# Weight stream of a streaming encoder: one-chunk loads against loads of one, two and four chunks with rows up to 32 KB

## The edit

The 124 chunks are loaded in 49 transfers: 22 of four chunks, 9 of two and 18 of one. A transfer fills neighbouring slots of the ring and never wraps around its end. In memory the chunks of one transfer are laid out so that each partition's part of it is one contiguous row: 32 KB for four chunks, 16 KB for two, 8 KB for one. A transfer is issued when all the slots that it fills are free, and a consumer of any of its chunks waits until the whole transfer has landed. The order of the stream, the ring, the gathers and all the arithmetic are the same. Singles stand at chunks 88 to 95, which are loaded where layer 0 ends, and at 106 to 115 (pooling, output, `Q0` and keys of layer 1).

```diff
@@ -10,6 +10,7 @@
 
 
 
+import itertools
 import numpy as np
 import concourse.bass as bass
 from concourse import mybir
@@ -81,6 +82,16 @@
 BATCH = {v: b for b, vectors in enumerate(BATCHES) for v in vectors}
 STREAM = [(l,) + c for l in range(DEPTH) for c in ORDER[l]]
 PLACE = {c: n for n, c in enumerate(STREAM)}
+
+SIZES = [2, 2, 4, 4, 2] + [4, 4, 4, 2] * 5 + [4] + [1] * 8 + [2] + [4] * 2 + [1] * 10 + [4] * 2
+TRANSFERS = list(zip(itertools.accumulate(SIZES, initial=0), SIZES))
+LANDS_WITH = {n: first for first, count in TRANSFERS for n in range(first, first + count)}
+assert sum(SIZES) == len(STREAM) and all(first % RING + count <= RING for first, count in TRANSFERS)
+
+
+def landings(first):
+
+    return sum(1 for f, _ in TRANSFERS if f <= first and f % RING == first % RING)
 W_CHUNKS = [c for c in STREAM if c[1] in ("w", "ada")]
 W_ORDER = {c: i for i, c in enumerate(W_CHUNKS)}
 
@@ -252,7 +263,8 @@
 
         def wait_chunk(eng, chunk):
 
-            eng.wait_ge(ring_full[PLACE[chunk] % RING], 16 * (PLACE[chunk] // RING + 1))
+            first = LANDS_WITH[PLACE[chunk]]
+            eng.wait_ge(ring_full[first % RING], 16 * landings(first))
 
 
 
@@ -334,17 +346,19 @@
 
         @block.sync
         def _(sp):
-            for n, chunk in enumerate(STREAM):
-                if n >= RING:
-
-                    old = STREAM[n - RING]
+            for first, count in TRANSFERS:
+                for old in STREAM[first - RING:first - RING + count] if first >= RING else ():
+
                     if old[1] == "pool":
                         sp.wait_ge(pool_mm, old[0] + 1)
                     elif old[1] == "keys":
                         sp.wait_ge(score_mm, 2 * (old[0] + 1))
                     else:
                         sp.wait_ge(w_mm, W_ORDER[old] + 1)
-                sp.dma_start(ring[:, n % RING, :], weights[n]).then_inc(ring_full[n % RING], 16)
+                at_ = first % RING
+                sp.dma_start(ring[:, at_:at_ + count, :].rearrange("p c n -> p (c n)"),
+                             weights[first * P * CHUNK:(first + count) * P * CHUNK].rearrange("(p n) -> p n", p=P)
+                             ).then_inc(ring_full[at_], 16)
             sp.wait_ge(ln_ready, DEPTH)
             sp.dma_start(rows_in, rows_dram[:, :]).then_inc(rows_given, 16)
             sp.wait_ge(fin_ready, 1)
@@ -1123,7 +1137,7 @@
     def given(name, shape):
         return nc.dram_tensor(name, shape, F32, kind="ExternalInput").ap()
     args = [given("in_inputs", [P, NINPUT]), given("in_rows", [4, 512]),
-            given("in_weights", [len(STREAM), P, CHUNK]),
+            given("in_weights", [len(STREAM) * P * CHUNK]),
             [given(f"in_experts{l}", [EXPERTS, 2 * D]) for l in range(DEPTH)],
             nc.dram_tensor("out_x", [P, 256], F32, kind="ExternalOutput").ap()]
     build(nc, *args)
@@ -1166,6 +1180,7 @@
         else:
             g, i = at
             weights[n] = pair_of_rows(np.concatenate(group_columns(l, g), axis=1), i)
+    weights = np.concatenate([weights[first:first + count].transpose(1, 0, 2).reshape(-1) for first, count in TRANSFERS])
     vectors = [columns(v[l]) if v is not conv_w else
                np.asarray(v[l]).reshape(TAPS, KD, P).transpose(2, 1, 0).reshape(P, TAPS * KD)
                for l in range(DEPTH)
```

## The computation

```python
for l in range(DEPTH):                       # 2
    mod = silu(c) @ ada_w[l] + ada_b[l]      # 1024 x 6144
    h = rmsnorm(x, norm1_g[l]) * (1 + sc1) + sh1
    z = h @ w_in[l] + b_in[l]                # 1024 x 5120
    conv = silu(layernorm(causal_conv31(za * sigmoid(zb)))) @ w_conv_out[l]
    pool = (grouped trailing means over 2, 4, 8, 16 frames, minus the frame) @ pool_w[l] * pool_scale[l]
    x = x + g1 * ((sigmoid(ga) * conv + sigmoid(gb) * pool) @ w_out[l] + b_out[l])
    h = rmsnorm(x, norm2_g[l]) * (1 + sc2) + sh2
    q = h @ peer_wq[l]                       # 1024 x 2048, 8 heads, two halves each
    expert, gw = top 16 of (top 16 of q.keys1) x (top 16 of q.keys2), softmax
    x = x + g2 * sum_k gw * gelu(u_tab[expert] . h) * v_tab[expert]
out = rmsnorm(x, final_g)
```

## The kernel as it stood

| what | value |
|---|---|
| time, median of 3 runs | 699.24 us (697.36 to 699.82) |
| time of the profiled execution | 698.88 us |
| its span, slowest core (all cores) | 697.1 us (692.3 to 697.1) |
| TensorE busy | 456.9 us, 66% of the span |
| VectorE busy | 269.4 us, 39% |
| moved by DMA | 230.15 MB, mean 330 GB/s |
| mean granted TensorE clock, cores 0 to 7 | 0.741 to 0.762 |

### Profiler output for the unedited kernel

One profiled execution on the slowest core, in us unless ns is written; L12 is line 12 of the kernel. 1 busy time (PEld: TensorE's weight loads), 2 busy tenths in 40 slices (PEclk: granted clock), 3 DMA queues, 4 the chain that ended last, 5 costly groups with the idle time before them and its releaser, 6 DMA issues.

```text
span 697.1 us, 6989 instructions; the slowest of 8 cores (692.3 to 697.1 us)
## 1 busy us (share of the span) xinstructions
PE 456.9 (66%) x2514; PEld 164.6 (24%) x2514; DVE 269.4 (39%) x585; ACT 132.2 (19%) x437; POOL 114.7 (16%) x147
## 2 busy tenths in 40 slices
PE   1579986775942646766666655667796463875675
PEld 0224422221431211211211211112233221331221
DVE  1024990213377222322232423332384356434343
ACT  3001132302011111111111211222126112222222
POOL 1000051000021211222212312310013003223220
PEclk9769997688865666676766997999998766587555
DMA  8999999999999999999999999999999999999993
GB/s 270 345 341 339 346 323 346 337 338 346 334 335 338 336 336 340 345 334 333 337 331 342 344 343 333 334 341 330 301 342 340 336 334 344 339 334 331 329 339 139
DMA packets 31865, 230.15 MB, mean 330 GB/s; under 512 B 3540, under 2 KB 3668, under 8 KB 4056
## 3 DMA queue, kind: packets, MB, share of 16 engines
q1 hardware_dynamic: 18008, 130.17, 54.9%
q0 software_dynamic: 13680, 98.57, 42.2%
q10 hardware_dynamic: 144, 0.97, 0.5%
HBM read 229.57 MB, written 0.13 MB: 330 GB/s over the span
## 4 chain that ended last, share of the span: by engine, by line
DMA 64%; PE 22%; DVE 6%; ACT 3%; issue 3%; SPq 1%; DVEq 1%; POOL 0%; ACTq 0%
DMA gather<-in_experts,idx 45%; DMA ring<-in_weights 19%; PE ps L940 13%; PE ps L1108 4%; DVE product L843 2%; PE ps L901 1%; PE ps L955 1%; SPq L347 1%; PE ps L1087 1%; PE ps L1028 1%; ACT wz L574 1%; ACT rows_sb L483 1%; ACT acts L567 0%; POOL gather L423 0%; DVE red L622 0%
## 5 line engine op out<-in xcount | busy, mean ns | idle before, releaser
L843 DVE SCALAR_TENSOR_TENSOR product<-gather,ps 128x1024 f32<-128x1024 f32 x94 | 114.8, 1221 | 239.0 <-DMA gather<-in_experts,idx 236.6
L1108 PE MATMUL ps<-gather,wz 128*32 128x256 f32 (+1 forms) x504 | 121.1, 695 | 122.3 <-ACT wz L574 122.3
L940 PE MATMUL ps<-ring,gather 128*32 128x256 f32 (+2 forms) x768 | 151.3, 569 | 26.9 <-DMA ring<-in_weights 15.0
L423 POOL DMA_INDIRECT gather<-in_experts,idx x93 | 87.8, 944 | 396.9 <-PE ps L1108 251.7
L1087 PE MATMUL ps<-h_rows,sel 128*128 128x512 f32 x188 | 91.6, 580 | 0.0
L940 PEld LDWEIGHTS ps<-ring,gather 128*32 128x32 f32 (+2 forms) x768 | 53.0, 145 | 115.3 <-issue 85.8
L901 PE MATMUL ps<-ring,c_act 128*32 128x256 f32 x768 | 66.1, 481 | 14.6 <-DMA ring<-in_weights 14.6
L567 ACT ACTIVATE acts<-dots 128x1 f32<-128x1 f32 x94 | 19.1, 203 | 295.4 <-DVE product L843 295.4
L1108 PEld LDWEIGHTS ps<-gather,wz 128*32 128x32 f32 (+1 forms) x504 | 20.7, 147 | 175.1 <-ACT wz L574 173.1
L1087 PEld LDWEIGHTS ps<-h_rows,sel 128*128 128x128 f32 x188 | 38.4, 253 | 80.3 <-issue 45.3
L483 ACT ACTIVATE rows_sb<-ps 128x512 f32<-128x512 f32 (+2 forms) x21 | 12.3, 586 | 157.8 <-PE ps L940 154.1
(11 more groups left out here) (138 smaller groups left out, 219.3 us busy)
## 6 DMA issues: line engine op xcount, KB each, us to landing
ring<-in_weights SPq DMA_DIRECT2D x124, 1024.0 KB, 32.7
gather<-in_experts,idx POOLq DMA_INDIRECT x93, 21.8
inputs<-in_inputs ACTq DMA_DIRECT2D x1, 951.0 KB, 9.9
out_x<-gather SPq DMA_DIRECT2D x1, 128.0 KB, 1.8
gather<-in_experts,idx_single POOLq DMA_INDIRECT x2, 16.5
product<-in_rows SPq DMA_DIRECT2D x1, 8.0 KB
```

Source lines behind the costliest of these rows:

```text
L423: pool.indirect_dma_start(gather[:, n % GBUF, :], None, experts[l][:, :], bass.IndirectOffsetOnAxis(ap=idx[:, half, pair:pair + 1], axis=0 ...
L843: dve.scalar_tensor_tensor(product[:, 0, :].rearrange("p (b n) -> p b n", b=2), gather[:, n % GBUF, 0:D].rearrange("p (b n) -> p b n", b=2 ...
L940: last = pe.matmul(ps[part * count:(part + 1) * count, bank, 0:width], src[:, k, at_:at_ + count], ring[:, slot, w:w + width], start=(k == 0),
L1108: last = pe.matmul(ps[q * s:(q + 1) * s, V_BANK, 0:width], wz[:, n % NWZ, 63 - col:63 - col + s], gather[:, n % GBUF, D + q * width:D + (q ...
```

## Measured

Run time went up by 1.7%.

The changed kernel takes 710.04 us, median of 4 runs (709.26 to 710.92), beside 698.3 us (696.96 to 699.82) for the kernel before, timed with it: a ratio of 1.0173, 95% interval 1.0157 to 1.0189. The prediction was 695 us, range 685 to 704. The change made the kernel 12 us slower.

A forecast was written before the change was run, and what follows sets the result against it. The prediction took the DMA engines to bound the kernel, busy 0.98 to 1.00 of every stretch shown. It summed 699.2 minus 6 (rate) plus 1.5 (running dry) to about 695 us, range 685 to 704.

The forecast's parts named there:

- Both terms of its sum: For the whole kernel: the DMA rate, 4 to 8 us less, and the time the engines run dry, 0 to 3 us more.
- the 0 to 3 us that it allowed: Time the DMA engines run dry where the layers meet and at the routing of layer 0: 0 to 3 us.
- the 4 to 8 us that it took off for fewer packets: Weight loads: fewer packets with 32 KB rows save an estimated 1 to 2% of the weights' 383 us.
- a load is held for three chunks at most: Weight queue: a group waits up to three chunks of about 3.1 us; median landing after 32.7 us keeps it mostly filled.
- The later first gather: Routing of layer 0: first gather near 210 instead of 203.5 us, covered by queued weights, costing nothing at the end.
- the single loads there: Where the layers meet, shortest issue to landing 8.7 us: single loads remain; with layer 0's routing, 0 to 3 us allowed.
- The strongest way to the other side: Larger rows bring no rate or hold up gathers; engines idle 7 us around 205 and 500 us: 706 us; slower 0.16.

## Review

### Why the prediction was wrong

The kernel is bound by its DMA engines until the last gathers have landed: 230.15 MB at about 339 GB/s while they are busy. Its time is the packets' time plus the time in which the engines have nothing to do. The prediction said so, and that step holds. Both terms of its sum were wrong: the engines ran dry for longer than the 0 to 3 us that it allowed, and the 4 to 8 us that it took off for fewer packets didn't come.

**The main cause: the engines run dry twice because loads are held for a group of slots.** In the changed kernel the slowest core lost 9.3 us between 200 and 220 us and 5.3 us around 510 us, together 14.6, and the time rose by 12 us. Over all eight cores the mean span grew by 11.1 us, while the mean time of all packets stayed at 680 us; so in this trace the loss is dry time. With four chunks (64 to 67) loaded singly the first hole closed and the kernel took 703.92 us; with ten others (96 to 105) loaded singly the second closed and it took 707.05; with both, 701.2 us. The kernel before took 699.3 us on that chip.

- *The first hole, at the routing of layer 0.* The step was: a load is held for three chunks at most, some 9 us, against a queue of some 30 us, so it is covered. That counts a slot as free when its turn in the stream comes. The slot of the keys (chunk 53) isn't: TensorE reads that chunk twice, and its second use comes after all of the second queries. The view of SyncE's waits of the kernel before has it in one line, 13.3 us for the matmul of the scores. Before, one chunk stood behind this slot; in the change the four of one transfer do (64 to 67), and three of them, 9 us of DMA work, are what was missing.
- *The later first gather.* The prediction saw it (near 210 instead of 203.5 us; it was 215.9) and called it free, as the queued weights cover it. By itself it is free: with single loads as before, and only TensorE waiting until a whole group had landed, the first gather went out at 211.5 us and the kernel took 699.29 us, beside 699.39 before. By itself the holding of the loads is free here too: with single loads, and only SyncE waiting until the slots of a whole group were free, the engines were 0.99 busy between 205 and 220 us. The hole comes only when both meet: with both waits grouped and rows of 8 KB the engines were 0.64 busy in the same 15 us, 5.4 us lost. In the changed kernel the queue is shorter by 9 us and the gathers that would replace it start 12 us later. The failed step is that each was judged against the slack of the kernel before, as if the other weren't there.
- *The second hole, where the layers meet.* The shortest time from issue to landing, 8.7 us, is some three chunks of queue, and the prediction named it and trusted the single loads there. Those singles are chunks 88 to 95. The thin queue lasts further, through 96 to 105, which go as transfers of 2, 4 and 4: they are issued at 509.1, 517.4 and 525.0 us, some 8 us apart. With only SyncE's wait grouped the kernel took 702.21 us, 2.8 more than before, and this hole is what its stretches show: 1.8 to 2.4 us between 500 and 520 us on seven of the eight cores.

**The rate.** The prediction's gain of 4 to 8 us from fewer, longer packets didn't come. The weight queue's packets fell from 18008 to 7208 and their time stayed at 383 us on the slowest core. The estimate rested on no row, as the prediction says itself: weights and gathers both came in rows of 8 KB before, so their like rates (21.3 and 20.9 GB/s for each engine) told nothing of longer ones. (8 KB of weights take 385 ns by these figures, where the prediction has 386; nothing hangs on it.) Where it can be isolated, the long rows cost time instead. Of two kernels with both stretches loaded singly, which differ in the row length alone, the one with rows up to 32 KB took 701.2 us and the one with 8 KB rows 697.92 us, 3.3 us apart. They ran on two chips, on which the kernel before took 699.32 and 699.39 us. Between 20 and 160 us, where weights move alone, their cores have 333 to 336 GB/s against 338 to 340; the changed kernel with nothing but its rows put back to 8 KB, on the first of these chips, has 339 to 341. The changed kernel itself has 335 to 338. The Trainium skill's page "HBM Reference" (Specifications) states a share of about 358 GB/s for each core when both cores of a pair stream. The traces agree in so far as no core went above 341 in these 140 us. The Trainium skill's page "DMA: Bandwidth & Descriptors" (Bandwidth) has larger transfers come nearer to the peak, with 425 GB/s at 16 MB, on one core alone. With all eight cores at work no run here shows this: transfers of 4 MB moved no more than those of 1 MB.

**The sum.** By the ratios to the kernel before, which come from three separate timings (the result, and one on each of the two chips): the changed kernel +1.73%, with 8 KB rows +1.18%, with only the two stretches loaded singly +0.28%, with both of these -0.24%. So of 12 us the grouped waits took an estimated 8 to 10 and the long rows 3 to 4. The strongest way to the other side that the prediction named (no rate, engines idle around 205 and 500 us for 7 us, 706 us) was the right mechanism at half its size; its chance was put too low. Another part of it, that larger rows hold up the gathers, has no sign in the queues: the gathers' packets took 290 us on the slowest core, and 294 before.

**What stays open.** Why long rows move slower isn't shown; rows of 16 KB alone weren't tried. Nor is it shown how their 3 to 4 us enter the changed kernel, whose packets took no longer in all: between 205 and 220 us the engines lost more there (9.0 us) than with rows of 8 KB (5.4), but with long rows and chunks 96 to 105 loaded singly they lost 6.3, on the chip of the 5.4. Last, it isn't shown why the kernel with rows of 8 KB and both stretches loaded singly is 1.5 us faster than the kernel before; it has 59 completions instead of 124, and no view here puts a time to one.

### What to carry to other kernels

When DMA bounds the kernel, ask of every change to the loads how many microseconds of work stay queued in the thinnest place, and take two delays that fall in the same place together: each of the two grouped waits was free near 210 us, and both together left the engines dry for 5.4 us with rows of 8 KB and for 9.3 us in the changed kernel. Look in the waits of the issuing engine for a slot that is freed out of turn (here one that is read twice), since everything behind it in the same queue waits too, and never let a larger transfer contain it. Don't book a gain in rate for larger packets where the profile shows only one size of packet: it says nothing of another size until one is run.

### What the runs showed of the hardware

A row of 32 KB went as one packet. The change took 10800 packets from the weight queue: 9600 because 22 transfers of four and 9 of two have one row for each partition instead of four or two, and 1200 for 75 transfers fewer, 16 small packets each (those under 512 B fell from 3540 to 2340).

Kernels with most weights in rows of 32 KB moved them more slowly than kernels with rows of 8 KB alone, with the DMA engines fully busy in both: 333 to 336 GB/s on each core against 338 to 340 with the same transfers, and 335 to 338 in the changed kernel; over all four kernels with long rows, 331 to 338. With transfers of four chunks and 8 KB rows the rate was that of single chunks, 338 to 340.
